# A hybrid decoder step on one core: start-up in halves, two weight splits earlier, and the attention's gates computed token-major beside the value tiles

## The chip, the cores and the metric

The kernel runs on one core of a Trainium2 chip. The metric is the device time of one execution in microseconds, the median of several runs; lower is better. TensorE multiplies (its weight loads are shown as PEld), ScalarE (ACT), VectorE (DVE) and GpSimd (POOL) work on elements, SyncE (SP) issues most of the transfers. Each engine works its own instructions in order and waits on semaphores.

## The reference

576 tokens (512 of a prompt, 8 x 8 sample tokens) pass through two layers of width 1024, in float32. Cut to what matters here:

```python
h = rms_norm(x, norm_g[i, 0])
# layer 0: u = h @ w_pw1 + b; gated; depthwise convolution of 31 taps; layer norm; silu; @ w_pw2
# layer 1: z = h @ w_in  ->  q, six k/v parts, g
gates = jax.nn.sigmoid(g.reshape(B, T, N_KV, N_REP, 3))          # 48 per token
# compressed, selected and windowed attention
return gates[..., 0:1] * o_cmp + gates[..., 1:2] * o_sel + gates[..., 2:3] * o_win
# both layers then:
x = x + rms_norm(m, norm_g[i, 1])
f = squared_relu_mlp(rms_norm(x, norm_g[i, 2]), w_ff1[i], w_ff2[i])
x = x + rms_norm(f, norm_g[i, 3])
gate = jax.nn.sigmoid(x @ w_ple_gate[i] + b_ple_gate[i])
x = x + gate * (p[i] @ w_ple[i])
```

The sample tokens also attend to caches; their compressed keys and values are computed from cache pages (the "compression units" below).

## The kernel before

Activations stand feature-major: `x` is 8 chunks of 128 features by 576 tokens. A `dense` stage computes tiles of 128 output features by 576 tokens. Each float32 product is made of three: high part of the weights by high part of the input, high by low, low by high (`products`, lines 712 to 714, each over two halves of 288 tokens). So every weight block (128 x 2048, two tiles' worth) is split first: ScalarE copies it to `w_hi` (line 1201), GpSimd subtracts to `w_lo` (line 636, `split_weights`). The inputs are split in the same way: ScalarE writes the high part `ha` (`hi_part`, line 1219), VectorE the low part `hb` (`lo_part`, line 1605, a subtraction of two tensors in SBUF). Blocks are loaded by SP in the order of the list `BLOCKS` into two places, and each load waits until its place is free; the order of each engine's instructions is that of the code, written by hand.

In a dense stage the first two tiles run chunk by chunk as the input's parts arrive, the others tile by tile. `W_OF[stage]` is the number of a stage's first block, `FIRST[stage]` that of its first tile; a tile t uses the PSUM banks 2(t % 3) and 2(t % 3) + 1 and waits until tile t - 3 was read.

The places that the change touches, in the order of time:

- Start. x arrives in four transfers, then the constants `con` (identity, the matrix of means, pick, eps) and the parameters. ScalarE squares each chunk, TensorE sums the squares (`stats(0)`, line 782), ScalarE takes the root (`std`, line 1261), VectorE the reciprocal (line 1598), TensorE spreads it (`spread`, line 809). VectorE writes the normed chunk to `sq` (line 1625), from which the parts for stage `pw1` are made. The convolution then runs on VectorE (lines 1715 to 1721) from pw1's tiles on, beside the compression units on TensorE (line 861); TensorE's `mean` (line 894) needs all of it.
- The last compression unit before `pw2` (u = NOW - 1, 16 matmuls): `stats(1)`, the second-layer output of the unit before (`compress_out`, line 880) and `spread(1)` stand between its matmuls.
- Layer 1's projections: `norm_hi("nsa")` and then stage `q`. Its second weight block is split when the first tile is due.
- The gates. A tile `gates` of its own holds 48 features by 576 tokens (line 933); ScalarE's sigmoid writes it to `gates_f`. The value tiles `v_tok` are token-major: 5 tiles of 128 tokens by 256 features, in two parts (lines 947 to 949). Behind them 5 transposes (line 958, `gates_t`) turn the gates, and ScalarE copies them to `gates`. SP loads `w1` over the weights of the first value part, and then `k_kept`.
- The end. The last tile of `gate1` passes ScalarE's sigmoid (line 1320) and VectorE's multiplication and addition (lines 1684 and 1685), and `y` is stored (line 605).

## Time and profile before

| | |
|---|---|
| median of 3 runs | 1762.35 us (1762.0 to 1767.16) |
| profiled execution | 1762.66 us, span 1760.9 us |
| TensorE, matmuls | 1690.1 us busy, 96% of the span |
| VectorE | 757.8 us, 43% |
| ScalarE | 625.0 us, 35% |
| GpSimd | 603.8 us, 34%, of it 453.0 us the weights' low parts (98 of 4624 ns) |
| chain that ended last | 85% TensorE |

The span runs from the first to the last instruction of the profiled execution; its own time has 1.8 us around it. Times in rows are microseconds from the span's start. "Idle before" is how long the engine waited before the instruction, and for whom. PEclk is the clock granted to TensorE: 1.00 is 2.4 GHz, 0.50 is 1.2 GHz, and what lies between is a stretch with both. Matmuls overlap, so their shown length is more than their distance; the pieces of the chain give the distance.

### The profile page before, as it was taken

What the parts mean: (1) busy time and instruction counts of PE and PEld (TensorE: products, weight loads), DVE (VectorE), ACT (ScalarE), POOL (GpSimd) and SP (SyncE); (2) the same over time, 40 slices, a digit from 0 to 9 for tenths busy, and PEclk for the clock granted to TensorE, in tenths of its full rate; (3) what the DMA queues carried; (4) which work ended last, traced back from release to release, by engine and by line L of the source; (5) the groups of instructions that cost most, each with busy time, mean ns of one, the idle gap of its engine ahead of it and who ended that gap; (6) DMA issues with size and microseconds to landing.
All of it is one profiled execution on the core that took longest, in us unless ns stands there. A gap on an engine that the chain in (4) does not pass through costs nothing.

```text
span 1760.9 us, 31103 instructions
## 1 busy us (share of the span) xinstructions
PE 1690.1 (96%) x13335; PEld 1575.6 (89%) x13335; DVE 757.8 (43%) x1101; ACT 625.0 (35%) x972; POOL 603.8 (34%) x286
## 2 busy tenths in 40 slices
PE   6999999999999999998999878999899999999998
PEld 5998879899999999898999545668799999999988
DVE  4999971610312122454054757884340121312252
ACT  4211064432313122344222446874342231313232
POOL 4551323243333333233333004665324343333312
PEclk9999999999999999999999998999899999999999
DMA  8229804133232222052246871001212222222212
GB/s 256 76 94 164 244 28 161 73 123 141 96 122 73 96 72 84 37 192 73 62 128 184 299 247 50 2 1 63 95 49 76 90 76 96 72 96 72 87 58 78
DMA packets 63084, 184.27 MB, mean 105 GB/s; under 512 B 23123, under 2 KB 24291, under 8 KB 48803
## 3 DMA queue, kind: packets, MB, share of 16 engines
q1 hardware_dynamic: 62274, 181.37, 31.4%
q8 instruction: 105, 1.72, 0.4%
q10 hardware_dynamic: 128, 0.88, 0.3%
q14 instruction: 33, 0.26, 0.0%
q0 software_dynamic: 544, 0.03, 0.0%
HBM read 171.22 MB, written 16.45 MB: 107 GB/s over the span
## 4 chain that ended last, share of the span: by engine, by line
PE 85%; DVE 4%; ACT 3%; SPq 2%; DMA 2%; issue 2%; POOL 1%; ACTq 0%; DVEq 0%
PE ps L712 23%; PE ps L714 23%; PE ps L713 22%; PE ps L861 5%; PE ps L1144 2%; PE ps L1134 2%; PE ps L1161 2%; DVE x L1668 1%; POOL w_lo L636 1%; PE ps L980 1%; SPq L555 1%; DMA big<-k_kept 1%; ACT big L1532 1%; SPq L544 1%; PE ps L1027 1%
## 5 line engine op out<-in xcount | busy, mean ns | idle before, releaser
L636 POOL TENSOR_TENSOR w_lo<-w_raw,w_hi 128x2048 fp32r<-128x2048 f32 x98 | 453.0, 4624 | 846.4 <-ACT w_hi L1201 846.4
L712 PE MATMUL ps<-ha,w_hi 128*128 128x288 f32 x1920 | 571.4, 298 | 15.4 <-DVE hb L1676 5.6
L713 PE MATMUL ps<-hb,w_hi 128*128 128x288 f32 x1920 | 567.8, 296 | 0.0
L714 PE MATMUL ps<-ha,w_lo 128*128 128x288 f32 x1920 | 567.6, 296 | 0.0
L712 PEld LDWEIGHTS ps<-ha,w_hi 128*128 128x128 f32 x1920 | 362.2, 189 | 23.7 <-issue 13.8
L713 PEld LDWEIGHTS ps<-hb,w_hi 128*128 128x128 f32 x1920 | 362.6, 189 | 0.0
L714 PEld LDWEIGHTS ps<-ha,w_lo 128*128 128x128 f32 x1920 | 362.5, 189 | 0.0
L712 PE MATMUL ps<-hid_hi,w_hi 128*128 128x288 f32 x1024 | 301.9, 295 | 0.0
L714 PE MATMUL ps<-hid_hi,w_lo 128*128 128x288 f32 x1024 | 301.7, 295 | 0.0
L713 PE MATMUL ps<-hid_lo,w_hi 128*128 128x288 f32 x1024 | 301.6, 295 | 0.0
L1201 ACT ACTIVATE w_hi<-w_raw 128x2048 fp32r<-128x2048 f32 x98 | 186.9, 1907 | 169.9 <-PE ps L714 165.1
L714 PEld LDWEIGHTS ps<-hid_hi,w_lo 128*128 128x128 f32 x1024 | 192.3, 188 | 0.0
L713 PEld LDWEIGHTS ps<-hid_lo,w_hi 128*128 128x128 f32 x1024 | 192.1, 188 | 0.0
L712 PEld LDWEIGHTS ps<-hid_hi,w_hi 128*128 128x128 f32 x1024 | 192.0, 188 | 0.1
L1640 DVE SCALAR_TENSOR_TENSOR sq<-ps,sq_sum 128x576 f32<-128x576 f32 x64 | 48.4, 756 | 283.7 <-PE ps L714 283.6
L1719 DVE SCALAR_TENSOR_TENSOR ps<-big,par,ps 128x512 f32<-128x512 f32 x224 | 148.2, 748 | 0.0
L1651 DVE TENSOR_TENSOR mix<-ps,mix 128x576 f32<-128x576 f32 x48 | 36.4, 758 | 236.8 <-PE ps L714 236.6
L687 POOL TENSOR_SCALAR big<-big,gates 128x128 f32<-128x128 f32 (+3 forms) x128 | 83.6, 667 | 152.6 <-DVE big L1933 152.4
L1287 ACT ACTIVATE sq<-sq 128x576 f32<-128x576 f32 x64 | 43.9, 686 | 253.4 <-DVE sq L1640 189.5
L1605 DVE TENSOR_TENSOR hid_lo<-sq,hid_hi 128x576 fp32r<-128x576 f32 x64 | 64.0, 1000 | 97.9 <-ACT hid_hi L1219 97.9
L1532 ACT ACTIVATE big<-ps,big 128x128 f32<-128x128 f32 (+3 forms) x128 | 66.4, 533 | 24.9 <-DVE big L1925 24.7
L1618 DVE TENSOR_TENSOR sq_sum<-sq_sum,sq 128x576 f32<-128x576 f32 x36 | 30.0, 833 | 73.2 <-ACT sq L1256 72.5
(248 smaller groups left out, 1998.6 us busy)
## 6 DMA issues: line engine op xcount, KB each, us to landing
w_raw<-in_w SPq DMA_DIRECT2D x98, 1024.0 KB, 4.8
ring<-in_sel_pages SPq DMA_DIRECT2D x64, 256.0 KB, 3.9
ring<-in_cmp_pages SPq DMA_DIRECT2D x40, 256.0 KB, 4.4
attn_t<-in_win SPq DMA_DIRECT2D x16, 512.0 KB, 6.9
cmp_hb<-in_cmp_pages SPq DMA_DIRECT2D x16, 256.0 KB, 4.7
big<-in_cmp_pages SPq DMA_DIRECT2D x16, 256.0 KB, 3.9
x<-in_x SPq DMA_DIRECT2D x4, 576.0 KB, 5.5
out_y<-x SPq DMA_DIRECT2D x8, 288.0 KB, 2.1
```

Source lines behind the costliest of these rows:

```text
L636: nc.gpsimd.tensor_tensor(w_lo[j % 2][:, :], w_raw[:, k, :], w_hi[j % 2][:, :].bitcast(F32), ALU.subtract).then_inc(w_ready, 1)
L687: nc.gpsimd.tensor_scalar(rows, rows, rec_p[:, col:col + 1], gates[:, n, gate:gate + 1], ALU.mult, ALU.mult).then_inc(p_scaled, 1)
L712: nc.tensor.matmul(to, wh, chunk(hi, k, a * HT, HT), start=k == 0, stop=False)
L713: nc.tensor.matmul(to, wh, chunk(lo, k, a * HT, HT), start=False, stop=False)
L714: return nc.tensor.matmul(to, wl, chunk(hi, k, a * HT, HT), start=False, stop=k == C - 1)
L861: last = nc.tensor.matmul(ps[:, UNIT_BANK[u], 0:252], w[:, 8 * half + j, :], chunks[:, half:half + 63, at:at + 4], start=half + j == 0, st ...
L1201: nc.scalar.activation(w_hi[j % 2][:, :], w_raw[:, k, :], ACT.Copy).then_inc(w_hi_ready, 1)
L1287: nc.scalar.activation(raw(name, m), raw(name, m), ACT.Square).then_inc(hid_squared, 1)
L1532: last = nc.scalar.activation(p_p[:, i % 4, e, keys], ps[:, 2 * (i % 2) + e, keys], ACT.Exp, bias=nmax_p[:, col:col + 1], accum_out=sum_p[ ...
L1605: nc.vector.tensor_tensor(chunk(lo, k), src, chunk(hi, k).bitcast(F32), ALU.subtract).then_inc(lo_ready, 1)
L1640: nc.vector.scalar_tensor_tensor(halves(r), slot(t), 0.0, halves(sq_sum[:, :]), ALU.max, ALU.mult).then_inc(dve_freed, 1)
L1719: on_way.append(step(nc.vector.scalar_tensor_tensor(to, e, w, sums, ALU.mult, ALU.add)))
```

## The change

Five edits:

1. The constants are laid out anew: matrix of means and eps first (129 columns, a transfer ahead of x, semaphore `mean_in`), the identity last. TensorE sums x's squares as they come, and ScalarE takes the root before it splits weights. The first weight block is loaded, copied and subtracted in halves; stage pw1 starts with the first half, and waits for the second at its fifth chunk. The second block is loaded ahead of the small tables and split on ScalarE behind the fifth chunk's high part (`beside`), on GpSimd as soon as that is done.
2. In the last compression unit `compress_out` and `stats(1)` stand behind 8 matmuls and `spread(1)` behind 12.
3. Block q + 1 is split before `norm_hi("nsa")`.
4. The stages `gates` and `gates_t` are gone. In each of the first five value tiles TensorE first computes 128 tokens by 48 gates into the tile's second bank; ScalarE's sigmoid writes them to `gates` from there.
5. gate1's last tile goes through ScalarE, VectorE and the store in two halves of 288 tokens.

```diff
@@ -62,9 +62,9 @@
-CON, NCON = columns([("ident", P), ("mean", P), ("pick", 4 * P), ("eps", 1), ("cos", T), ("sin", T), ("causal", P),
+CON, NCON = columns([("mean", P), ("eps", 1), ("pick", 4 * P), ("cos", T), ("sin", T), ("causal", P),
...
-                     ("win_add", DT), ("block_no", 16), ("own_e", P)])
+                     ("win_add", DT), ("block_no", 16), ("own_e", P), ("ident", P)])
@@ -73,8 +73,8 @@
-          ("q", C, "A" * C), ("kv_cmp", 4, "A" * 4), ("k_rot", 4, "A" * 4), ("gates", 1, "A"), ("v_tok", 2 * TT, "A" * 2 * TT),
-          ("gates_t", 1, "A"), ("out", C, "A" * C)] + mlp_stages(1)
+          ("q", C, "A" * C), ("kv_cmp", 4, "A" * 4), ("k_rot", 4, "A" * 4), ("v_tok", 2 * TT, "A" * 2 * TT),
+          ("out", C, "A" * C)] + mlp_stages(1)
@@ -471,10 +474,11 @@
+            first, late = CON["pick"][0], CON["cos"][0]
+            sp.dma_start(con[:, 0:first], ext["con"][:, 0:first]).then_inc(mean_in, 16)
...
-            late = CON["cos"][0]
-            sp.dma_start(con[:, 0:late], ext["con"][:, 0:late]).then_inc(consts_in, 16)
+            sp.dma_start(con[:, first:late], ext["con"][:, first:late]).then_inc(consts_in, 16)
@@ -549,8 +553,11 @@
                         rows = ext["w1"] if src == "w1" else ext[src][row]
+                    if i == 0:
+                        sp.dma_start(to[:, 0:WB // 2], rows[:, 0:WB // 2]).then_inc(w0_in, 16)
+                        to, rows = to[:, WB // 2:], rows[:, WB // 2:]
                     sp.dma_start(to, rows).then_inc(block_in[k], 16)
-                if i == 0:
+                if i == 1:
                     for m in range(C):
@@ -600,11 +607,15 @@
-            for m in range(C):
+            for m in range(C - 1):
...
+            sp.wait_ge(x_half, 1)
+            sp.dma_start(out["y"][:, C - 1, 0:HT], x[:, C - 1, 0:HT]).then_inc(stored, 16)
+            sp.wait_ge(x_ready, 6 * C)
+            sp.dma_start(out["y"][:, C - 1, HT:], x[:, C - 1, HT:]).then_inc(stored, 16)
...
-            sp.wait_ge(stored, 16 * (C + NB))
+            sp.wait_ge(stored, 16 * (C + 1 + NB))
@@ -636,11 +647,17 @@
-            split_weights(0, 1)
+            pool.wait_ge(w0_hi_ready, 1)
+            nc.gpsimd.tensor_tensor(w_lo[0][:, 0:WB // 2], w_raw[:, 0, 0:WB // 2], w_hi[0][:, 0:WB // 2].bitcast(F32),
+                                    ALU.subtract).then_inc(w0_ready, 1)
+            pool.wait_ge(w_hi_ready, 1)
+            nc.gpsimd.tensor_tensor(w_lo[0][:, WB // 2:], w_raw[:, 0, WB // 2:], w_hi[0][:, WB // 2:].bitcast(F32),
+                                    ALU.subtract).then_inc(w_ready, 1)
+            split_weights(1, 2)
...
-                split_weights(m + 1, min(m + 2, C))
+                split_weights(max(m + 1, 2), min(m + 2, C))
@@ -663,14 +680,14 @@
-            pool.wait_ge(tile_done, FIRST["gates"] + 1)
+            pool.wait_ge(tile_done, FIRST["v_tok"] + TT)
...
-            pool.wait_ge(act_freed, FREED[FIRST["gates_t"]][1])
+            pool.wait_ge(gates_out, TT)
@@ -714,10 +731,15 @@
-                pe.wait_ge(w_ready, W_OF[stage] + 1)
+                if stage == "pw1":
+                    pe.wait_ge(w0_ready, 1)
+                else:
+                    pe.wait_ge(w_ready, W_OF[stage] + 1)
...
+                    if stage == "pw1" and k == C // 2:
+                        pe.wait_ge(w_ready, 1)
@@ -744,6 +766,8 @@
+                        if stage == "gate1" and (m, a) == (C - 1, 0):
+                            last.then_inc(half_done, 1)
@@ -810,8 +834,9 @@
+            pe.wait_ge(mean_in, 16)
+            stats(0)
             pe.wait_ge(consts_in, 32)
-            stats(0)
             spread(0)
@@ -852,10 +877,10 @@
-                        if (u, half, j) == (NOW - 1, 0, 4):
+                        if (u, half, j) == (NOW - 1, 1, 0):
+                            compress_out(u - 1)
...
-                        elif (u, half, j) == (NOW - 1, 1, 2):
-                            compress_out(u - 1)
+                        elif (u, half, j) == (NOW - 1, 1, 4):
@@ -925,15 +950,6 @@
-            t = FIRST["gates"]
-            slot_free(t)
-            for a in range(2):
-                for k in range(C):
-                    for w, h in ((wg_hi, ha), (wg_lo, ha), (wg_hi, hb)):
-                        last = nc.tensor.matmul(slot(t)[0:48, a, :], w[:, 48 * k:48 * k + 48], chunk(h, k, a * HT, HT),
-                                                start=k == 0 and (w, h) == (wg_hi, ha), stop=k == C - 1 and h is hb)
-            last.then_inc(tile_done, 1)
-
@@ -943,22 +959,17 @@
                     to = ps[:, 2 * (t % 3), 0:256]
+                    if part == 0:
+                        for k in range(C):
+                            for h, w in ((ha, wg_hi), (ha, wg_lo), (hb, wg_hi)):
+                                nc.tensor.matmul(ps[:, 2 * (t % 3) + 1, 0:48], chunk(h, k, i * P, P), w[:, 48 * k:48 * k + 48],
+                                                 start=k == 0 and (h, w) == (ha, wg_hi), stop=k == C - 1 and h is hb)
                     for k in range(C):
...
                     last.then_inc(tile_done, 1)
-
-            t = FIRST["gates_t"]
-            slot_free(t)
-            pe.wait_ge(act_freed, FREED[FIRST["gates"]][1])
-            for i in range(TT):
-                rows = P if i < PT else NS
-                last = nc.tensor.transpose(ps[0:rows, 2 * (t % 3), 48 * i:48 * i + 48], gates_f[:, i * P:i * P + rows],
-                                           tab("ident")[0:48, 0:48])
-            last.then_inc(tile_done, 1)
-
@@ -1223,12 +1234,14 @@
-            def norm_hi(name, count, last_reader=None):
+            def norm_hi(name, count, last_reader=None, beside=None):
...
                     hi_part(name, k, raw(name, k), (raw_ready, count + k + 1))
+                    if beside is not None and k == C // 2:
+                        beside()
@@ -1316,6 +1329,14 @@
+                    if (layer, m) == (1, C - 1):
+                        act.wait_ge(half_done, 1)
+                        nc.scalar.activation(mix[:, m, 0:HT], slot(FIRST["gate1"] + m)[:, 0, :], ACT.Sigmoid,
+                                             bias=pcol("b_ple", C * layer + m)).then_inc(gate_half, 1)
+                        tile(f"gate{layer}", m)
+                        nc.scalar.activation(mix[:, m, HT:], slot(FIRST["gate1"] + m)[:, 1, :], ACT.Sigmoid,
+                                             bias=pcol("b_ple", C * layer + m)).then_inc(act_freed, 1)
+                        continue
@@ -1327,10 +1348,14 @@
                 square(0, m, x[:, m, :])
-            split_weight(0)
+            act.wait_ge(mean_in, 16)
+            std(0)
+            act.wait_ge(w0_in, 16)
+            nc.scalar.activation(w_hi[0][:, 0:WB // 2], w_raw[:, 0, 0:WB // 2], ACT.Copy).then_inc(w0_hi_ready, 1)
+            act.wait_ge(block_in[0], LOADED[0])
+            nc.scalar.activation(w_hi[0][:, WB // 2:], w_raw[:, 0, WB // 2:], ACT.Copy).then_inc(w_hi_ready, 1)
+            norm_hi("conv", 0, beside=lambda: split_weight(1))
             act.wait_ge(consts_in, 32)
-            std(0)
-            norm_hi("conv", 0)
             act.wait_ge(wg_in, 32)
@@ -1405,6 +1430,7 @@
             std(5)
+            split_weight(W_OF["q"] + 1)
             norm_hi("nsa", RAW_OF["nsa"], FIRST["ple0"])
@@ -1426,22 +1452,16 @@
-            act.wait_ge(tile_done, FIRST["gates"] + 1)
-            nc.scalar.activation(halves(gates_f), slot(FIRST["gates"])[0:48], ACT.Sigmoid).then_inc(act_freed, 1)
...
+                if part == 0:
+                    nc.scalar.activation(gates[0:rows, i, :], ps[0:rows, 2 * (t % 3) + 1, 0:48], ACT.Sigmoid).then_inc(gates_out, 1)
...
-            t = FIRST["gates_t"]
-            act.wait_ge(tile_done, t + 1)
-            for rows, i, n in ((P, 0, PT), (NS, PT, 1)):
-                last = nc.scalar.activation(gates[0:rows, i:i + n, :], ps[0:rows, 2 * (t % 3), 48 * i:48 * (i + n)].rearrange(
-                                                "p (i c) -> p i c", c=48), ACT.Copy)
-            last.then_inc(act_freed, 1)
@@ -1680,6 +1700,16 @@
+                    if (layer, m) == (1, C - 1):
+                        for a, tokens in enumerate((slice(0, HT), slice(HT, T))):
+                            if a == 0:
+                                dve.wait_ge(gate_half, 1)
+                            else:
+                                dve.wait_ge(act_freed, FREED[FIRST["gate1"] + m][1])
+                            after(step(nc.vector.tensor_tensor(mix[:, m, tokens], mix[:, m, tokens], emb[:, m, tokens], ALU.mult)))
+                            nc.vector.tensor_tensor(x[:, m, tokens], x[:, m, tokens], mix[:, m, tokens], ALU.add).then_inc(
+                                x_half if a == 0 else x_ready, 1)
+                        continue
@@ -1805,6 +1835,7 @@
+                    dve.wait_ge(gates_out, TT)
```

Line numbers move by 10 to 31 in the changed kernel: 1201 is 1212 there, 1219 is 1230, 1256 is 1269, 1261 is 1274, 712 is 729.

ScalarE's instructions at the start, before (`big<-x` are the squares, `ha<-sq` the high parts of the eight chunks):

```order
L1256 ACTIVATE big<-x 128x576 x8
L1201 ACTIVATE w_hi_50<-w_raw 128x2048
L1261 ACTIVATE rstd_q<-ps,con 128x144
L1219 ACTIVATE ha<-sq 128x576 x8
L1335 ACTIVATE wg_hi<-w_gates 128x384
L1201 ACTIVATE w_hi_52<-w_raw 128x2048
```

and in the changed kernel:

```order
L1269 ACTIVATE big<-x 128x576 x8
L1274 ACTIVATE rstd_q<-ps,con 128x144
L1354 ACTIVATE w_hi_50<-w_raw 128x1024
L1356 ACTIVATE w_hi_50<-w_raw 128x1024
L1230 ACTIVATE ha<-sq 128x576 x5
L1212 ACTIVATE w_hi_52<-w_raw 128x2048
L1230 ACTIVATE ha<-sq 128x576 x3
```

The root moved ahead of the first block's copy, now in two halves, and the second block's copy moved between the fifth and the sixth high part; GpSimd's subtractions follow the copies.

ScalarE's instructions ahead of stage q, before (`big<-ps,c_vec` belongs to a compression unit, the last row is q's first tile):

```order
L1261 ACTIVATE rstd_q<-ps,con 128x144
L1219 ACTIVATE ha<-sq 128x576 x8
L1356 ACT_TABLE_LOAD
L1356 ACTIVATE big<-ps,c_vec 128x252
L1201 ACTIVATE w_hi_52<-w_raw 128x2048
L1418 ACTIVATE big<-ps 128x576
```

and in the changed kernel:

```order
L1274 ACTIVATE rstd_q<-ps,con 128x144
L1212 ACTIVATE w_hi_52<-w_raw 128x2048
L1230 ACTIVATE ha<-sq 128x576 x8
L1381 ACT_TABLE_LOAD
L1381 ACTIVATE big<-ps,c_vec 128x252
L1444 ACTIVATE big<-ps 128x576
```

The copy of block q + 1 moved ahead of the eight high parts.

TensorE's instructions where the first value tile begins its value products, before (`wg_hi` and `wg_lo` are the parts of the gates' weights; the first three rows are the last chunk of the tile `gates`):

```order
L933 MATMUL ps<-ha,wg_hi 48x288
L933 MATMUL ps<-ha,wg_lo 48x288
L933 MATMUL ps<-hb,wg_hi 48x288
L947 MATMUL ps<-w_hi_50,ha 128x256
L948 MATMUL ps<-w_lo_51,ha 128x256
L949 MATMUL ps<-w_hi_50,hb 128x256
```

and in the changed kernel:

```order
L965 MATMUL ps<-wg_hi,ha 128x48
L965 MATMUL ps<-wg_lo,ha 128x48
L965 MATMUL ps<-wg_hi,hb 128x48
L968 MATMUL ps<-w_hi_50,ha 128x256
L969 MATMUL ps<-w_lo_51,ha 128x256
L970 MATMUL ps<-w_hi_50,hb 128x256
```

The gates' matmuls have changed sides (the tokens are now the stationary operand), and 24 of them stand ahead of each of the first five value tiles, where 48 stood once.

## Rows read from the trace of the kernel before

**Rows 1.** The page, section 4: the chain that ended last, shares by engine.
```profile
PE 85%; DVE 4%; ACT 3%; SPq 2%; DMA 2%; issue 2%; POOL 1%; ACTq 0%; DVEq 0%
```

**Rows 2.** Timeline of the start: start us, length us, engine, line, tiles, [idle before].
```profile
10.73 3.73 PE L782 MATMUL ps<-big,con 128*32 128x144 f32 x64 [10.73 <-DMA par<-in_par]
...
13.42 1.91 ACT L1201 ACTIVATE w_hi<-w_raw 128x2048 fp32r<-128x2048 f32 x1 [3.02 <-DMA w_raw<-in_w]
...
15.24 0.36 ACT L1261 ACTIVATE rstd_q<-ps,con 128x144 f32<-128x144 f32 x1
...
15.48 4.52 POOL L636 TENSOR_TENSOR w_lo<-w_raw,w_hi 128x2048 fp32r<-128x2048 f32 x1 [14.26 <-ACT w_hi L1201]
...
17.73 1.54 DVE L1625 SCALAR_TENSOR_TENSOR sq<-x,par,ps 128x576 f32<-128x576 f32 x2 [0.94 <-PE ps L809]
...
19.30 1.32 DVE L1605 TENSOR_TENSOR hb<-sq,ha 128x576 fp32r<-128x576 f32 x1
...
20.76 0.58 PE L712 MATMUL ps<-ha,w_hi 128*128 128x288 f32 x1 [3.07 <-DVE hb L1605]
...
36.40 0.40 PE L712 MATMUL ps<-ha,w_hi 128*128 128x288 f32 x1 [1.07 <-POOL w_lo L636]
```

**Rows 3.** VectorE's timeline and the chain (start us, us, what) near 1204.
```profile
1204.10 1.19 DVE L1605 TENSOR_TENSOR ha<-attn_t,hid_lo 128x576 fp32r<-128x576 f32 x1 [0.56 <-ACT hid_lo L1219]
...
1204.68 5.01 POOL w_lo L636
```

**Rows 4.** Timeline at the mean and at the last compression unit.
```profile
229.22 0.26 DVE L1702 TENSOR_SCALAR big<-big,par 128x64 f32<-128x64 f32 x1
...
230.38 1.24 PE L894 MATMUL ps<-sq_sum,con 128*128 128x288 f32 x4
...
246.79 4.54 POOL L636 TENSOR_TENSOR w_lo<-w_raw,w_hi 128x2048 fp32r<-128x2048 f32 x1 [9.57 <-ACT w_hi L1201]
...
251.79 0.76 DVE L1605 TENSOR_TENSOR hb<-sq,ha 128x576 fp32r<-128x576 f32 x1 [0.65 <-PE ps L861]
```

**Rows 5.** Timeline around q; last a window: us, busy PE, PEld, DVE, ACT, POOL, PEclk, DMA, GB/s.
```profile
805.09 0.38 ACT L1261 ACTIVATE rstd_q<-ps,con 128x144 f32<-128x144 f32 x1 [1.51 <-PE ps L782]
...
809.05 0.76 DVE L1605 TENSOR_TENSOR hb<-sq,ha 128x576 fp32r<-128x576 f32 x1
...
821.88 9.07 POOL L636 TENSOR_TENSOR w_lo<-w_raw,w_hi 128x2048 fp32r<-128x2048 f32 x2 [24.50 <-ACT w_hi L1201]
...
826.52 0.58 PE L712 MATMUL ps<-ha,w_hi 128*128 128x288 f32 x1 [3.54 <-issue]
...
826.00:830.00 4.00, 3.48 (x15) 3.51 (x16) 0.00 (x0) 0.28 (x1) 4.00 (x2) 0.57 0.61 215
```

**Rows 6.** Chain pieces, groups by line, timeline, and one window, of matmuls and loads.
```profile
918.85 6.30 PE ps L933 x48
...
925.15 0.12 PE ps L947
...
125.69 3.46 PE ps L823 x32
...
972.51 7.36 PE L1009 MATMUL ps<-k_cmp_p,big 128*128 128x64 f32 x64 [0.57 <-ACT k_cmp_p L1465]
...
939.57 0.34 SPq L552 DMA_DIRECT2D w<-in_w  x1
...
942.70 0.56 SPq L595 DMA_DIRECT2D big<-k_kept  x1
...
955.11 1.09 PE L967 MATMUL ps<-big,qbd 128*64 128x64 f32 x30 [0.76 <-DMA big<-k_kept]
...
130.00:132.00 2.00, 2.00 (x7) 1.59 (x6) 1.97 (x4) 0.00 (x0) 2.00 (x1) 0.51 0.34 61
```

**Rows 7.** Timeline of the end, ScalarE and VectorE.
```profile
1755.95 0.74 ACT L1320 ACTIVATE mix<-ps,par 128x576 f32<-128x576 f32 x1 [5.61 <-PE ps L714]
...
1756.73 0.76 DVE L1684 TENSOR_TENSOR mix<-mix,emb 128x576 f32<-128x576 f32 x1 [4.80 <-ACT mix L1320]
```

More of the change, by code:

```diff
@@ L286, in program @@
         wg_lo = sb("wg_lo", [P, C * 48], F32R)
-        gates_f = sq_sum[0:48, :]
         rope_tmp = big[:, at:at + 2 * T].rearrange("p (c t) -> p c t", t=T)
@@ L386, in program @@
         tables_in = sem("tables_in")
+        mean_in = sem("mean_in")
+        w0_in, w0_hi_ready, w0_ready = sem("w0_in"), sem("w0_hi_ready"), sem("w0_ready")
+        half_done, gate_half, x_half = sem("half_done"), sem("gate_half"), sem("x_half")
         x_in = [sem(f"x_in{i}") for i in range(4)]
@@ L432, in program @@
         gate_moved = sem("gate_moved")
+        gates_out = sem("gates_out")
         c_mm, c_there = sem("c_mm"), sem("c_there")
```

## The prediction, made before the changed kernel was run

> **What bounds the kernel now.** I read the chain of waits first. Eighty-five per cent of it is TensorE, mostly the three product lines 712 to 714 [rows 1]. So a microsecond counts only where TensorE stops, where its products become dearer, or behind its last product. Then I read the timeline at the five places that the diff touches. In each the reader is to find what ends TensorE's wait, and what runs on VectorE and GpSimd at that moment.
>
> One pattern decides two of these places. VectorE's `hb<-sq,ha` subtraction reads two tensors in SBUF. Undisturbed it takes about 0.75 us. At 19.30 it takes 1.32 and ends at 20.62, 0.62 after GpSimd's w_lo subtraction ends at 20.00 [rows 2]; the one that starts at 809.05, with GpSimd idle, takes 0.76 [rows 5]. The one at 1204.10 ends 0.6 after GpSimd's multiplication, and GpSimd's next operation, ready at that moment, takes 5.01 instead of some 4.6 [rows 3]. So a low-part subtraction on VectorE stands until a running split on GpSimd is over, and gets its turn before the next one. Operations that read PSUM (`sq<-x,par,ps`, 17.73) run on. Each "split earlier" in this change moves 4.6 us of GpSimd work onto such subtractions.
>
> **The start.** Statistics begin at 10.73, when the last constant is in, and end at 14.46. The root waits for ScalarE until 15.24; 2.49 later VectorE writes the first sq, and dense pw1 starts at 20.76. The second pair of tiles starts at 36.40 after 1.07 of waiting for w_lo, so the first pair ended at 35.33 [rows 2].
> In the changed kernel the statistics follow the squares. The last x, some 0.3 later for the small transfer ahead of it, is squared by about 10.8, the root starts at 11.2, so sq(0) at 11.2 + 2.49 = 13.7. The first weight block was copied by ScalarE from 13.42 (landed just before); its first half should be there at about 12.1. Copy 1.0, subtraction 4.52 / 2 = 2.3: GpSimd is busy 13.15 to 15.45. lo(0) gets its turn at 15.5 and ends at 16.1, where dense pw1 starts: 4.6 earlier. GpSimd's second half then holds lo(1) until 18.4, which the cold matmuls hide.
> The price comes at the fifth chunk. A lo part follows each 1.4 us, so hi(4) ends at 22.0; the new copy of block 1 takes ScalarE until 23.9, GpSimd subtracts from 23.95 to 28.5, and lo(5) waits until 29.1. TensorE has finished chunk 4 by 25.7 to 27: it stands 2 to 3.4 us. Three chunks of 1.6 us remain, so the first pair ends at 33.9, or at 35.5 if the clock falls in that gap. Block 1 is ready, the wait of 1.07 is gone, and pair two starts at 33.9 to 35.5 instead of 36.40: 0.9 to 2.5 saved. I take 1.6.
> This reaches the layer. The convolution on VectorE ends at 229.48, 0.9 before TensorE begins the mean that needs it at 230.38 [rows 4]; it starts from the same pair, so it moves by nearly the same amount, and neither holds the other for more than a few tenths.
>
> **The statistics inside the last compression unit.** GpSimd's split of the second pw2 block runs from 246.79 to 251.33, and lo(0) starts at 251.79 [rows 4]. The new order puts the second-layer output ahead of the statistics and only four matmuls between these and the spread, so the factors come about 1.5 us sooner, but that split stays where it was or comes 0.5 later, and lo(0) must wait for its end, so to 251.9. What remains is a shorter distance to lo(1). I take 0.5, between 0 and 1.
>
> **The block q+1 split early.** TensorE waits 3.54 us at 826.52, until the first of GpSimd's two splits from 821.88 is done. In the window around its end the granted clock is 0.57, mostly the 1.2 GHz level: 15 matmuls in 3.48 us, where 26 fit at 0.133 [rows 5], so 1.5 are lost. The wait costs 3.54 and 1.5, 5.0 in all. Moved behind the root at 805.09, the copy runs 805.5 to 807.4, hidden, and GpSimd from 807.45 to 812.05: over lo(0), which now starts at 809.05. It will end at 812.65 instead of 809.81; q starts 2.5 later. Left are 2.5, or 1.0 if the clock falls in this gap too. I take 1.8.
>
> **The end.** The sigmoid takes 0.74, the multiplication 0.76 and the addition the same [rows 7]. For half the tokens each is about half, with a fixed part of some 0.1: 0.3 less on each; the last store has half the bytes. 1.2 saved, between 0.9 and 1.4.
>
> **The gates.** They took 6.30 us for 48 matmuls, 0.131 each [rows 6]. Their transposes cost nothing: after them TensorE waits another 0.76 at 955.11 for k_kept. The new form is 5 tiles x 8 chunks x 3 = 120 matmuls, each with 128 stationary columns and 48 moving ones. Bounds: the value products with 128 stationary and 256 moving columns follow each other by 0.120. The compression's constant, 128 stationary columns and ONE moving, took 3.46 for 32: 0.108. The prompt's compressed scores, 128 stationary and 64 moving, took 7.36 for 64: 0.115 [rows 6]. From 256 moving columns to one the price hardly changes, so the stationary side sets it. I take 0.110, 13.2 us in all, against 6.3: 6.9 lost, within 6.7 and 8.1.
> The Trainium skill has a rule that would say otherwise ("TensorE: Matmul & The Clock Gate", back-to-back issue gap): for 1 to 64 moving columns a gap of about 60 cycles, 25 ns; by it the 120 would be an estimated 3 us, and the gates a gain of 3.3. The same page gives loading as columns over 1.2, 107 ns for 128, by which the gates cost 6.5 more. The row with one moving column sides with the second.
> Does anything hide it? The load of w1 is issued at 939.57, when the first five value tiles are done, since it overwrites their weights; k_kept's load is issued behind it at 942.70 and lands 12.4 later, which ends the wait at 955.11 [rows 6]. A value tile takes 24 x 0.120 = 2.88, so the first five ended 14.4 after the gates. They now end 5 x (2.64 + 2.88) = 27.6 after 918.85, at 946.4 instead of 939.5, so the load, its landing and all behind them move by 6.9. Gates ready earlier release the small transfers, which are not late. The additional waits (qbd's clearing behind part 0, its copies) end by 949.
>
> **The sum.** +6.9 - 1.6 - 0.5 - 1.8 - 1.2 = +1.8 us. The profiled execution took 1762.66 with a span of 1760.9, and the runs' median is 1762.35; so 1764.
>
> **The rivals.**
> *Clock.* The gates' tiles use 48 columns per 0.11 us. Around the one-column matmuls the granted clock fell to 0.51 (130 to 132) [rows 6]. If it falls in the new tiles, each fall costs, as at 826.52, about 1.5; up to four fit. Against it: the 64-column scores ran at a steady 0.115 for 7.4 us in a row. Two falls give 1767, four 1770. From three falls on it is slower than the bound.
> *Cheap short matmuls.* If moving columns set the price, 120 x 0.120 x 48/256 = 2.7, so the gates gain 3.6 and the total is -8.7: 1753.7. Only the overlap of loads with other work speaks for it; the one-column row is against it. It decides (3.5 more gained than the other terms' 5.1, hence 1757) once a matmul takes under 0.051 us: 120 x 0.051 = 6.1, the gates at -0.2.
> *No hold by GpSimd.* If lo parts pass the splits, because ScalarE's copy comes a little later and VectorE is first each time, the start saves 4.6 + 1.07 = 5.7 less what the convolution does not follow, say 4.5, the middle 2, q 5.0: 6.9 - 4.5 - 2 - 5.0 - 1.2 = -5.8, 1756.6. The holds of [rows 2, 3] speak against it.
> *Part of the gains doesn't come* (cold after both gaps, middle 0): +6.9 - 0.9 - 0 - 1.0 - 0.9 = +4.1, 1766.4: the upper end of my own case.
>
> **How the numbers follow.** A measurement of this kernel tells about 0.3%, 5.3 us, from no change: faster below 1757, slower above 1767.6. My case (1760 to 1767) 0.62; clock 0.20, of which about 0.15 lies above 1767.6; cheap matmuls 0.08; no hold 0.10, half of it below 1757. With 0.03 more for both edges of my case: faster 0.12, same 0.70, slower 0.18. The range 1757.5 to 1770 leaves out the cheap matmuls and the worst of the clock.
>
> **What the new profile would show.** Dense pw1 starting at 16 to 17 us; a wait of TensorE of 2 to 3.4 us for `hb` inside its first pair, with GpSimd's split above it; pair two at 34 to 35.5. The wait of 3.54 gone, one of some 2.5 for `hb` before q. Five value tiles at 5.5 us each, the first part ending 6.9 later relative to its start, and k_kept's wait moved with it. The last VectorE pair at 0.4 each. I am wrong if the 48-column matmuls are spaced well under 0.1 us, if the clock dips there, or if no low part ends 0.6 behind a split.

## The result, and the profile of the changed kernel

| | before | changed |
|---|---|---|
| median | 1763.51 us (11 runs) | 1771.36 us (11 runs, 1768.91 to 1774.91) |
| profiled execution | 1762.66 us, span 1760.9 | 1771.62 us, span 1769.8 |

The ratio is 1.0042, with a 95% interval from 1.0032 to 1.0053: 7.4 us slower (5.6 to 9.3). I had forecast 1764 and a range up to 1770. The profiled execution shows 8.9 us of span more. In ratios below, 0.1% is 1.8 us, and what stands in brackets behind a ratio is its 95% interval. The runs of one kernel spread over 4 to 17 us, so a ratio of medians of 6 to 12 of them is good to 2 to 4 us, and a trace tells where the time went in one execution.

The chain's shares by engine (the page, section 4), answering to [rows 1]:

```profile
PE 87%; DVE 5%; ACT 4%; issue 1%; DMA 1%; POOL 1%; SPq 0%; ACTq 0%; DVEq 0%
```

The timeline of the start, answering to [rows 2] (L806 are the statistics, L729 is `pw1`'s first product line):

```profile
10.40 1.03 PE L806 MATMUL ps<-big,con 128*32 128x144 f32 x16 [0.38 <-ACT big L1269]
11.56 0.38 ACT L1274 ACTIVATE rstd_q<-ps,con 128x144 f32<-128x144 f32 x1 [0.64 <-PE ps L806]
...
16.02 2.34 POOL L654 TENSOR_TENSOR w_lo<-w_raw,w_hi 128x1024 fp32r<-128x1024 f32 x1
16.20 2.78 DVE L1625 TENSOR_TENSOR hb<-sq,ha 128x576 fp32r<-128x576 f32 x1
...
19.13 0.58 PE L729 MATMUL ps<-ha,w_hi 128*128 128x288 f32 x1 [4.53 <-DVE hb L1625]
...
25.10 4.61 POOL L647 TENSOR_TENSOR w_lo<-w_raw,w_hi 128x2048 fp32r<-128x2048 f32 x1 [6.73 <-ACT w_hi L1212]
...
25.62 4.70 DVE L1625 TENSOR_TENSOR hb<-sq,ha 128x576 fp32r<-128x576 f32 x1 [0.34 <-ACT ha L1230]
...
30.37 0.40 PE L729 MATMUL ps<-ha,w_hi 128*128 128x288 f32 x1 [1.15 <-DVE hb L1625]
...
35.27 0.30 PE L729 MATMUL ps<-ha,w_hi 128*128 128x288 f32 x1
```

GpSimd's second half began 0.18 before lo(0) was ready and held it until 18.98, 0.62 behind its own end. The split of block 1 held lo(5) until 30.32. Pair two starts at 35.27 instead of 36.40.

The last compression unit and `pw2`: timeline, then a window (columns as in [rows 5]), answering to [rows 4]:

```profile
246.17 4.52 POOL L647 TENSOR_TENSOR w_lo<-w_raw,w_hi 128x2048 fp32r<-128x2048 f32 x1 [10.16 <-ACT w_hi L1212]
...
249.52 1.79 DVE L1625 TENSOR_TENSOR hb<-sq,ha 128x576 fp32r<-128x576 f32 x1 [0.96 <-ACT ha L1230]
...
251.46 0.37 PE L729 MATMUL ps<-ha,w_hi 128*128 128x288 f32 x1 [3.12 <-DVE hb L1625]
...
252.00:256.00 4.00, 4.00 (x21) 4.00 (x20) 4.00 (x7) 3.84 (x7) 0.00 (x0) 0.57 0.01 4
```

The low part was ready 2.3 earlier and stood until GpSimd was done. TensorE, with less work left beside it, was idle for 3.12 us, and then ran mostly at the 1.2 GHz level.

The same window before, where it had waited 0.94, at full clock:

```profile
252.00:256.00 4.00, 3.18 (x22) 2.97 (x23) 3.32 (x6) 3.91 (x6) 0.00 (x0) 1.00 0.01 4
```

The timeline ahead of stage `q`, answering to [rows 5]:

```profile
807.27 4.52 POOL L647 TENSOR_TENSOR w_lo<-w_raw,w_hi 128x2048 fp32r<-128x2048 f32 x1 [9.96 <-ACT w_hi L1212]
...
808.98 3.44 DVE L1625 TENSOR_TENSOR hb<-sq,ha 128x576 fp32r<-128x576 f32 x1
```

The gates: pieces of the chain (SPq L559 is the issue of `w1`'s load), then windows, answering to [rows 6]:

```profile
916.20 2.59 PE ps L965 x24
...
921.75 2.59 PE ps L965 x24
...
928.79 2.59 PE ps L965 x24
...
935.84 2.59 PE ps L965 x24
...
941.39 2.59 PE ps L965 x24
...
946.98 0.34 SPq L559
...
950.24 12.20 DMA big<-k_kept
962.48 1.15 PE ps L978 x32
```
```profile
922.00:926.00 4.00, 4.00 (x30) 4.00 (x31) 1.44 (x1) 3.58 (x4) 2.11 (x1) 0.80 0.15 32
926.00:930.00 4.00, 4.00 (x31) 4.00 (x29) 3.97 (x3) 0.48 (x2) 2.44 (x1) 0.77 0.01 4
930.00:934.00 4.00, 4.00 (x26) 4.00 (x26) 3.95 (x6) 0.00 (x0) 0.00 (x0) 0.66 0.00 0
```

A block of 24 gate matmuls takes 2.59, 0.108 each. From block to block the distances are 5.55, 7.04, 7.05 and 5.55: twice the clock fell in the value products behind a block, for 1.5 us each. The load of `w1` is issued at 946.98, 30.8 after the first gate product, where it was 20.7 (939.57 behind 918.85). K_kept's wait ends at 962.48, 46.3 after that product, where it was 36.3.

TensorE's waits in the page stage (the sample tokens' attention to the selected pages; 1002 to 1062), timeline:

```profile
1014.15 0.33 PE L1120 MATMUL ps<-big,sq 64*32 64x64 f32 x4 [4.20 <-issue]
...
1058.50 0.33 PE L1120 MATMUL ps<-big,sq 64*32 64x64 f32 x4 [3.42 <-issue]
```

In the kernel before, the long one of them stood elsewhere, and a second took 1.09 at 1018.67:

```profile
1027.49 0.26 PE L1109 MATMUL ps<-big,sq 64*32 64x64 f32 x4 [3.09 <-issue]
```

The end, answering to [rows 7]:

```profile
1766.09 0.50 ACT L1337 ACTIVATE mix<-ps,par 128x288 f32<-128x288 f32 x1 [2.69 <-PE ps L731]
...
1766.63 0.46 DVE L1709 TENSOR_TENSOR mix<-mix,emb 128x288 f32<-128x288 f32 x1 [2.24 <-ACT mix L1337]
```

Placing the same instruction of both traces side by side gives an account of the profiled 8.9 us: start -1.2 (at the mean), last compression unit +1.1, stage q -2.6, gates to k_kept +10.0, page stage with the prompt's attention behind it +3.5, layer 1's MLP -0.7, end -1.2. By these rows the four other edits bring 3.9 together.

### The profile page after: what moved, and what is told of

The parts are those of the page before. It is cut to its first block, busy times and chain, and to the rows that moved or that the text cites. A ratio compares the mean times of both kernels' runs of the same rounds, so it can differ in the third digit from the quotient of the medians.

```text
span 1769.8 us, 31253 instructions
## 1 busy us (share of the span) xinstructions
PE 1701.6 (96%) x13402; PEld 1584.7 (90%) x13402; DVE 764.9 (43%) x1103; ACT 624.9 (35%) x976; POOL 603.1 (34%) x287
## 4 chain that ended last, share of the span: by engine, by line
PE 87%; DVE 5%; ACT 4%; issue 1%; DMA 1%; POOL 1%; SPq 0%; ACTq 0%; DVEq 0%
PE ps L729 23%; PE ps L731 23%; PE ps L730 22%; PE ps L886 6%; PE ps L1145 2%; PE ps L1155 2%; PE ps L1172 2%; DVE hb L1625 1%; DVE x L1688 1%; PE ps L1038 1%; PE ps L991 1%; PE ps L965 1%; DMA big<-k_kept 1%; ACT w_hi L1212 1%; ACT big L1552 1%
## 5 line engine op out<-in xcount | busy, mean ns | idle before, releaser
L647 POOL TENSOR_TENSOR w_lo<-w_raw,w_hi 128x2048 fp32r<-128x2048 f32 x97 | 448.2, 4621 | 834.1 <-ACT w_hi L1212 834.1
L729 PE MATMUL ps<-ha,w_hi 128*128 128x288 f32 x1920 | 571.0, 297 | 18.0 <-DVE hb L1625 11.3
L729 PEld LDWEIGHTS ps<-ha,w_hi 128*128 128x128 f32 x1920 | 362.1, 189 | 26.1 <-issue 18.2
L729 PE MATMUL ps<-hid_hi,w_hi 128*128 128x288 f32 x1024 | 301.9, 295 | 0.0
L729 PEld LDWEIGHTS ps<-hid_hi,w_hi 128*128 128x128 f32 x1024 | 192.0, 187 | 0.1
```

What stands on the lines that cost most here:

```text
L647: nc.gpsimd.tensor_tensor(w_lo[j % 2][:, :], w_raw[:, k, :], w_hi[j % 2][:, :].bitcast(F32), ALU.subtract).then_inc(w_ready, 1)
L729: nc.tensor.matmul(to, wh, chunk(hi, k, a * HT, HT), start=k == 0, stop=False)
```

## The experiments

### Parts of the change, and the length of TensorE's stream

`gates_only` is the kernel before with edit 4 alone; `four_moves` is the changed kernel with the gates as before.

> The kernel before with edit 4 (the gates) alone. My reading of the changed kernel: 120 matmuls at 0.108 instead of 48 at 0.131, plus two falls of the clock of 1.5 us each in the value products that follow a gates block, plus 0.4, is +10.0 us at the wait for k_kept; behind it the selected-page stage loses another 3.5 us, because TensorE's instruction stream is 133 longer and its blocks of 256 instructions end at other places. Sum +13.5, so about 1777. The rival says that the clock fell, and the page stage lost, by chance of that execution or through another of the five edits: then the gates alone cost 6.7 to 7.5, about 1770.5.

> The changed kernel with the gates as before (a tile and transposes of their own), the other four edits kept. From the two traces: start -1.2, middle +1.1, block q+1 -2.5, end -1.3, so -3.9 us, about 1759.5, with the selected-page stage as in the kernel before (its stream is 2 instructions longer). If instead the four edits have a part in what the page stage lost, that stage is 3 us longer and the time about 1763.

Measured: gates_only 1775.34 us, ratio 1.0063 (1.0046 to 1.0080), +11.1 us; four_moves 1760.74, 0.9982 (0.9968 to 0.9996), -3.2 us. The two add up to 7.9, beside the measured 7.4. In gates_only the blocks start 7.04, 7.04, 7.05 and 5.56 apart: three falls. A fourth is in the fifth tile, whose block starts at 946.79 and whose value products run to 953.85 (the last row below is a window in them). The load of `w1` is issued there, 33.8 behind the first gate product, and k_kept's wait ends 49 behind it. This trace is of the slowest of the kernel's six executions, 1780.75 us, so its four falls need not be typical:

```profile
920.10 2.59 PE ps L943 x24
927.14 2.59 PE ps L943 x24
934.18 2.61 PE ps L943 x24
...
941.23 2.59 PE ps L943 x24
...
969.13 1.15 PE ps L956 x32
```
```profile
950.00:954.00 4.00, 4.00 (x23) 4.00 (x22) 0.00 (x0) 0.13 (x2) 0.10 (x1) 0.57 0.00 0
```

The next two change no work. They ask whether TensorE's stalls in the page stage are waits for its own instructions, fetched in blocks of 256 (the "block theory" in what follows). Behind a product of the layer-0 MLP stands an instruction of TensorE's sequencer:

```diff
 for k in range(C):
     last = products(m, k, a)
+    if layer_pad(stage, m, k, a):    # the first 135 (121) of them
+        pe.sem_inc(pads, 1)
```

> The kernel before with 135 semaphore increments that nobody waits for, one behind each of 135 products of TensorE in the layer-0 MLP. They do no work; they make TensorE's instruction stream 135 longer, as long as that of the changed kernel, ahead of the attention. If TensorE's stalls of 3 to 4 us in the selected-page stage are waits for the next block of 256 instructions, they move to where the changed kernel has them: a stall of some 4 us at the last four value products of b = 2 and one of 3.4 at b = 6, and the stage takes 3 to 4.7 us more: about 1767. If they come from the page transfers, or from the later arrival of k_kept, the stalls stay at 1017 and 1024 us and the time at 1763.5. If the increments cost issue time themselves, the MLP grows by a few us and the page stage does not.

> The changed kernel with 121 of the same increments. Its stream is then 135 + 121 = 256 longer than that of the kernel before at the attention, so the ends of the instruction blocks stand where they stood before. With the block theory the two stalls of 4.2 and 3.4 us go and one of about 3 and one of 1 come back: 3 to 4 us less, about 1768. If transfers cause them, nothing changes: 1771.4.

Measured: before_pad135 1765.9, ratio 1.0011 (0.9998 to 1.0025); after_pad121 1771.26, 1.0042 (1.0027 to 1.0056). The positions are as the block theory says. In the kernel before, 126 matmuls and their 126 loads, 252 instructions beside a few waits, stand between its two stalls. TensorE's timeline of before_pad135, with the stalls on the changed kernel's products (L1120 is the same line in both):

```profile
1014.97 0.26 PE L1120 MATMUL ps<-big,sq 64*32 64x64 f32 x4 [3.10 <-issue]
1058.44 0.33 PE L1120 MATMUL ps<-big,sq 64*32 64x64 f32 x4 [4.52 <-issue]
```

and of after_pad121, where one stall is left, on the products where the kernel before had its 3.09 (L1128 is L1109 there):

```profile
1039.65 0.26 PE L1128 MATMUL ps<-big,sq 64*32 64x64 f32 x4 [3.91 <-issue]
```

And in the changed kernel the transfers of 1011 to 1013 us, inside its stall, hold one packet of 16 KB of the instruction queue (q8) among a full load of pages:

```profile
q1 hardware_dynamic: 395, 0.76, 99.0%
q8 instruction: 1, 0.02, 3.1%
```

So the stall is a wait for instructions, and the length of the stream places it. But the time is not where I had it: by the ratios after_pad121 is not 3 us faster than the changed kernel. With one stall fewer it waits more for pages. The waits of the stage by cause, in the changed kernel and then in after_pad121:

```profile
PE ps L1120 <- issue: 7.6, 2, 4.2
...
PE ps L1038 <- DMA ring<-in_sel_pages: 1.7, 1, 1.7
```
```profile
PE ps L1046 <- DMA ring<-in_sel_pages: 6.1, 2, 4.6
PE ps L1128 <- issue: 3.9, 1, 3.9
```

In its profiled execution the stage, from the prompt's first compressed score product to the prompt's first score product behind the pages, is still 5.1 us shorter (93.5 against 98.6). A third fall of the clock in the gates' tiles and an arrival 0.9 later there take part of it back. The eighteen traces show how loosely the stage's length follows the stalls' places. In the six kernels whose stream is 133 to 135 longer it took 95.7 to 102.2, on average 98.2. In the twelve others it took 93.5 to 100.2, on average 95.3, all but one of them 96.0 or less. That is 2.9 us in the mean, with an overlap. Before_pad135's 102.2 is from an execution 6.8 us above its kernel's median.

### The gate products dealt out

```diff
-                    if part == 0:
-                        for k in range(C):
-                            for h, w in ((ha, wg_hi), (ha, wg_lo), (hb, wg_hi)):
...
                     for k in range(C):
+                        if part == 0:
+                            for h, w in ((ha, wg_hi), (ha, wg_lo), (hb, wg_hi)):
...
                         nc.tensor.matmul(to, chunk(ha, k, i * P, P), wh[:, 256 * k:256 * k + 256], start=k == 0, stop=False)
```

`gates_mixed` has it on the kernel before with edit 4; `mixed_pad123` adds 123 increments; `after_mixed` has it on the changed kernel, and `after_mixed_old_mid` leaves edit 2 out as well.

> The kernel before with the gates edit alone, and the gate products dealt out: three in front of each chunk's three value products, instead of 24 in front of the tile. The same 120 matmuls. In the three traces with gates blocks, two or three of the value tiles behind a block ran at the lower clock and took 4.44 us instead of 2.95. Theory: the block of 2.6 us, in which the weight loads set the pace and few columns move, brings the clock down; mixed finely, each tile takes 2.6 + 2.95 = 5.55 us without a fall, the gates cost 6.7 in place of 10 to 13, and the time is 1764 + 6.7 + about 2 for the page stage = 1772.5, against 1775.3 with blocks. Rival: the mean share of columns over a tile counts, not the block; then the clock falls as often, or more evenly, and the time stays at 1775.

> The mixed gates (the kernel before with 120 gate products dealt out among the value products) with 123 semaphore increments of TensorE in the MLP: 133 + 123 = 256, so instruction blocks end where they ended before. Block theory: the stalls at the last four value products of b = 2 and b = 6 go, one of about 4 us at b = 3 or so remains, and the page stage takes 94 to 96 us instead of 98 to 102: 1770.0 - 3 = 1767. If the position of the blocks does not matter on the whole, 1770.

> The changed kernel, all five edits, with the gate products dealt out among the value products. Clock theory: the two or three falls behind the gates blocks (1.5 us each) go and nothing else moves, so 1771.4 - 3 to 4.5, about 1767.5, with the time from the first gate product to the wait for k_kept near 42 us instead of 46. Rival: the falls only moved to other places, 1771.

> As the one above, with the order in the last compression unit as in the kernel before. In the traces with the edit (3 of 3) TensorE waits 3.1 us ahead of pw2 and works at the lower clock behind it, and the products from pw2's first to the next unit's output take 9.6 us instead of 8.5; so without it 1.1 us less, about 1766.4. Rival: the edit gives an earlier start of pw2 in other executions, and the two kernels are equal.

Measured: gates_mixed 1770.03 us, ratio 1.0046 (1.0028 to 1.0064); mixed_pad123 1770.98, 1.0035 (1.0019 to 1.0051); after_mixed 1770.56, 1.0038 (1.0020 to 1.0055); after_mixed_old_mid 1768.59, 1.0032 (1.0014 to 1.0050). None of the four traces has a fall of the clock in the five tiles; of the fifteen tiles with a block in front, nine have one. The issue of `w1`'s load in the chain of gates_mixed, and windows:

```profile
947.37 0.34 SPq L555
```
```profile
922.00:926.00 4.00, 4.00 (x37) 4.00 (x36) 0.00 (x0) 0.71 (x1) 0.00 (x0) 1.00 0.81 292
926.00:930.00 4.00, 4.00 (x37) 4.00 (x36) 1.93 (x1) 2.97 (x4) 2.72 (x1) 1.00 0.08 16
930.00:934.00 4.00, 4.00 (x37) 4.00 (x37) 3.97 (x4) 0.49 (x2) 1.84 (x1) 1.00 0.01 4
```

Its first gate product is at 919.74, so the load of `w1` is issued 27.63 behind it, and so it is in all four traces: 6.9 more than the 20.7 of before. With blocks it is 30.8, 32.3 and 33.8 (two, three and four falls), so a fall costs 1.5. K_kept's wait ends at 961.83, 42.1 behind the first gate product; in after_mixed (921.09 and 963.37) 42.3: 6 us more than the 36.3 of before, since k_kept's load also landed in 11.2 to 11.4 us instead of 12.4. The blocks cost 10 to 13 there. The medians see less of it: by the ratios gates_only to gates_mixed is 3.0 us, the changed kernel to after_mixed 0.7, each with an uncertainty of about 4. The local effect is shown; how much of it reaches the end is not. Mixed_pad123 is 1.9 us faster than gates_mixed by its ratio, again within 4. By the ratios edit 2 costs 1.1 us here (after_mixed to after_mixed_old_mid), also not clear of its uncertainty.

### The start, the last compression unit, and GpSimd's hold

`start_only` and `mid_only` are the kernel before with edit 1 and edit 2 alone; `three_moves` has edits 1, 3 and 5.

> The kernel before with the start-up edit alone: pw1's second pair at 35.2 instead of 36.4, so -1.2 at the first compression column (124.3). Of it nothing arrives where TensorE then reaches the mean at 226 and VectorE's last operation ahead of the second mean falls together with GpSimd's split of pw2's first block; over the executions -0.5, about 1763. Rival: the gain arrives whole, 1762.3, or the hold makes it a loss, 1765.

> The kernel before with the edit in the last compression unit alone. Pw2 starts 22.3 us behind the mean as before, since GpSimd's split holds lo(0) in either order; TensorE waits about 3.1 us ahead of it, and the first products run at 0.24 us: +1.1, about 1764.6. Rival: as I predicted, -0.5, 1763.

> The changed kernel without the gates edit and without the edit in the last compression unit; the start, block q + 1 and the end are kept. From the traces: -1.2, -2.5, -1.3, so -5.0 us, 1759, about 1 us less than with the compression-unit edit, because TensorE then waits 0.9 ahead of pw2 and not 3.1, and its clock doesn't fall behind that wait. Rival: that edit is neutral (it also lets the factors come sooner); then the time is that of the four moves, 1760.7, and pw2 starts no later than with it.

Measured: start_only 1762.86, ratio 0.9997 (0.9986 to 1.0008), -0.5 us; mid_only 1765.41, 1.0008 (0.9995 to 1.0021), +1.4; three_moves 1759.04, 0.9979 (0.9965 to 0.9993), -3.7, so only 0.5 below four_moves, the same kernel with edit 2. In mid_only TensorE again waits 3.1 us ahead of pw2 and then loses clock:

```profile
255.53 0.37 PE L715 MATMUL ps<-ha,w_hi 128*128 128x288 f32 x1 [3.12 <-DVE hb L1608]
```
```profile
255.00:259.00 4.00, 3.48 (x19) 3.51 (x20) 4.00 (x7) 3.94 (x6) 0.00 (x0) 0.73 0.01 4
```

What can take the start's gain is in the trace of three_moves. Its compression units ran at full clock between 140 and 160 us, where the kernel before shows 0.83, so TensorE came to the mean at 225.80, 4.6 earlier. There VectorE's last small operation met GpSimd's split:

```profile
227.91 4.58 DVE L1752 TENSOR_SCALAR big<-big,par 128x64 f32<-128x64 f32 x1
```
```profile
227.95 4.49 POOL L647 TENSOR_TENSOR w_lo<-w_raw,w_hi 128x2048 fp32r<-128x2048 f32 x1 [9.90 <-ACT w_hi L1226]
```
```profile
232.64 2.26 PE L919 MATMUL ps<-big,con 128*128 128x288 f32 x4 [5.60 <-DVE big L1752]
```

In the changed kernel it took 0.25, and the split began 3.4 later. The eighteen traces sort by that distance: begun 0.02 or 0.04 ahead of the split (before_pad135, three_moves) it took 4.57 and 4.58; begun 1.6 behind the split's start (mid_only, after_mixed, mixed_pad123) 2.93 to 2.95; 0.07 ahead or earlier, in the other thirteen, 0.25 or 0.26. So a few hundredths decide over 4 us. The five profiled executions in which it was held lie 1.4 to 6.8 us above the medians of their kernels, and of the thirteen others only two lie more than 1.1 above. That makes this a likely source of the spread of the runs; the executions without a trace can't show it.

`q_ahead` copies block q + 1 on ScalarE ahead of the root, `lo_first` makes GpSimd's second half wait for lo(0), both on three_moves; `best_start` is q_ahead with the second block's copy behind the eighth high part; `best_all` adds the last edit here, and `mean_split` is that edit alone on the kernel before:

```diff
 # q_ahead, on ScalarE
+            split_weight(W_OF["q"] + 1)
             std(5)
-            split_weight(W_OF["q"] + 1)
 # lo_first, on GpSimd, ahead of the second half
+            pool.wait_ge(lo_ready, 1)
 # best_start, on ScalarE
-                    if beside is not None and k == C // 2:
+                    if beside is not None and k == C - 1:
                         beside()
 # mean_split, on ScalarE
-                if u == LAST_K - 1:
-                    split_weight(W_OF["pw2"])
             for m in range(C):
                 act.wait_ge(centred, m + 1)
+                if m == 0:
+                    split_weight(W_OF["pw2"])
```

> As the three moves, with the split of block q + 1 one step earlier still: ScalarE copies it ahead of the root (std 5), not behind it. Theory (GpSimd's split holds VectorE's low parts): the root comes 0.5 us later, but GpSimd is done at about 810.2 instead of 811.8, so lo(0) ends at 810.8 instead of 812.4 and stage q starts 1.5 us earlier than in the three moves: about 1757.5. Rival (lo(0) waits for its own input or VectorE's queue, not for GpSimd): q starts 0.5 us later, 1759.5.

> As the three moves, with GpSimd's second half of the first block waiting for VectorE's first low part. In the changed kernel that half started at 16.02, 0.2 us before lo(0) could, and lo(0) took 2.78 us instead of 0.76. Theory: lo(0) now ends at about 17.0 and dense pw1 starts at 17.1 instead of 19.1; lo(5) is still held by the split of block 1, now until about 28.3, so the first pair gains 2 us: about 1757. Rival: the later second half makes TensorE wait at the fifth chunk or the later splits take it back; then the start gains nothing and it stays at 1759.

> Start, block q + 1 (copied ahead of the root) and end as in the last study, with the copy of the second weight block on ScalarE behind the eighth high part instead of the fifth. Theory: the fifth to eighth chunk of the first pair waited for lo(5), held by GpSimd's split of block 1 from 25.1 to 29.7 us; with that split behind the last low part TensorE no longer stops at the sixth chunk (30.4 in every kernel so far, however early pw1 starts), and pair two starts at about 34.0 instead of 35.3, when the split of block 1 is done. Of it 1.3 us at most can reach the end: 1755.9 - 1.3 = 1754.6. Rival: the split of block 1 is then the last to come and pair two starts at 35 or later, with no gain; or the 1.3 us are lost again at the layer norm's mean.

> As the one above, with the split of pw2's first block moved behind the first centred chunk. In the kernels whose TensorE came to the mean early (226 us: three moves, four moves, the padded kernel before) VectorE's last operation ahead of the second mean, 128 x 64, started within 0.05 us of GpSimd's split of that block and took 4.57 instead of 0.26 us, or waited for it less. Theory: this hold takes back what the start gains; without it pw2 starts 22.3 us behind the mean in every execution, and the time is 1 to 3 us below that of best_start, about 1752.5, and nearer together. Rival: the operation was slow by itself; then nothing changes, or ScalarE's squares come 1.9 us later and cost it.

> The kernel before with the split of pw2's first block behind the first centred chunk, and nothing else. In the profiled execution that split started at 232.65, behind the mean, so there it changes nothing; if in part of the executions it holds VectorE ahead of the second mean, the median falls by 1 to 2 us to about 1761.5 and the slowest executions go. Rival: no execution of the kernel before is held there, or ScalarE's later squares cost as much: 1763.

Measured: q_ahead 1755.93, 0.9960 (0.9944 to 0.9976); lo_first 1762.0, 0.9992 (0.9982 to 1.0001); best_start 1755.27, 0.9942 (0.9919 to 0.9964); best_all 1758.22, 0.9965 (0.9946 to 0.9984); mean_split 1766.54, 1.0011 (0.9994 to 1.0028). GpSimd and VectorE in q_ahead:

```profile
802.76 4.53 POOL L647 TENSOR_TENSOR w_lo<-w_raw,w_hi 128x2048 fp32r<-128x2048 f32 x1 [8.07 <-ACT w_hi L1226]
```
```profile
806.53 1.38 DVE L1645 TENSOR_TENSOR hb<-sq,ha 128x576 fp32r<-128x576 f32 x1
```

The split ends at 807.29 and lo(0) at 807.91, 0.62 later; it took 1.38 instead of 3.44. The same split, moved ahead of the root, holds less, and TensorE waits 0.46 us for lo(0) where it waits 2.51 in three_moves: the hold is shown. In lo_first lo(0) took 0.76 and pw1 began at 17.48, but TensorE then reached the sixth chunk early and stood for lo(5), still held by block 1:

```profile
30.43 0.40 PE L730 MATMUL ps<-ha,w_hi 128*128 128x288 f32 x1 [2.81 <-DVE hb L1646]
```

The clock fell behind that wait (0.84 and 0.73 in the two windows of 4 us from 29 us on), and pair two started at 36.85, later than before. Best_start removes that hold, and pair two starts at 34.35, as expected within 0.4. My edit at the mean was wrong: moved to 231.79 in best_all, the split held VectorE's first addition of squares (2.63 instead of 0.75), and so it did in mean_split; +1.9 us (-1.1 to 4.9) there. Best_start has the lowest median: 10.2 us (6.3 to 14.3) below the kernel before by its ratio. Q_ahead's 7.1 (4.2 to 9.9) is not clearly apart from it.

## Why the prediction failed

- **The gates, +6.9.** The price of a matmul was right, 0.108 measured in place of 0.110, and so was the distance: dealt out, the five tiles took 27.63 us to the load of `w1`, where I had 27.6, and that is 6.9 more than before. The step that failed is "so the load, its landing and all behind them move by 6.9" with the bounds "within 6.7 and 8.1": the term had no fall of the clock in it, which I kept as a rival with 0.20, and nothing for the page stage behind it. All three traces with the products in blocks have falls of 1.5 in the five tiles: the changed kernel two, after_pad121 three, gates_only four. At k_kept the term was 10 to 13 in them; gates_only's median has 11.1 (8.1 to 14.1) for the whole edit. My argument against it, 64-column scores at a steady 0.115 for 7.4 us, was one sample, and I had read its spacing and not what followed. The rival alone would not have met the time either: it says 1767 for two falls.
- **The Trainium skill's two rules.** With 48 moving columns a matmul took 0.108, not 0.025. The Trainium skill ("TensorE: Matmul & The Clock Gate", LDWEIGHTS) gives the load of a stationary operand as its columns over 1.2, an estimated 107 ns for 128, and the trace agrees. Its 25 ns (back-to-back issue gap) are given for a matmul by itself, without the load that each product here has; I should not have set them against a stream of both. The small products of the page stage undercut both: there 64 matmuls with 32 stationary columns (by that rule an estimated 27 ns) and 64 moving ones, each with its load, took 1.03 us in the kernel before, 0.016 each.
- **The last compression unit, -0.5.** Mis-signed in the traces, +1.1; the ratios say 1.4 (-0.9 to 3.7) in mid_only, 0.5 and 1.1 in the two other comparisons, none clear of zero. I saw that lo(0) would stand until GpSimd's end, but not that TensorE's own work, moved ahead of the statistics, had been what kept it busy there. In each of the five traces with the edit it waits 3.1 instead of 0.9 and runs at a lower clock behind it; in none of the thirteen others is there a fall.
- **The start, -1.6.** -1.2 at the first compression column; lo(0) missed its turn by 0.18 us (pw1 began at 19.1, not 16.1), while TensorE's wait inside the first pair was 1.15 instead of 2 to 3.4, since it began later. What sets pair two's start is lo(5), ready at 30.3 where I had 29.1: in lo_first `pw1` began 1.65 earlier and its sixth chunk at 30.43 all the same. The convolution moved along, as I said; what I had not looked at is what GpSimd does when TensorE reaches the mean earlier. By start_only's ratio 0.5 arrives at the end (-1.4 to 2.5).
- **Block q + 1, -1.8.** -2.6 in the trace; no run has this edit alone, nor the one at the end. The hold is as predicted (lo(0) until 812.42, predicted 812.65), and the wait of 3.54 is gone, which the profile had put down to "issue". TensorE waits 2.51 for lo(0), and the clock stayed at its full level behind that wait.
- **The end, -1.2.** -1.2 in the trace: ScalarE's half takes 0.50 and VectorE's 0.46.
- **Not in the sum: the page stage.** The profiled execution lost 3.5 us there and in the prompt's attention behind it. The stalls' places follow the length of the stream. What that costs is open: the traces' averages are 2.9 apart, and the three comparisons by ratio give 1.9 and 1.9 us in this direction and 0, each with an uncertainty of 2.5 to 4.

The medians of the two parts, +11.1 for the gates and -3.2 for the rest (I had -5.1), give 7.9, beside the measured 7.4. So of the 5.6 us that I missed, some 4 are the gates' term with all behind it, and the rest are gains that came smaller. The first is clear of its uncertainty of 3 us, the second, 1.9, is not. In the profiled execution it is 3.1 for the two falls, 3.5 for the page stage and 1.2 for the smaller gains, less 0.7 in the MLP. How much the falls alone are worth at the end stays open, since the medians give 3.0 and 0.7 for dealing the products out.

## What to carry to other kernels

Price a change of operand sides by the stationary columns, and then look at the clock of the dense products behind the short ones. Here dealing the short products out among the long ones removed the falls in four of four traces, although the medians don't clearly show the gain. When work is moved ahead on an engine that holds another one's operations, look for every operation which it will then meet, also a hundred microseconds later. And work of the bounding engine that fills a wait should stay in it: moving it out turned a wait of 0.9 us into one of 3.1, with a fall of the clock behind it in five of five traces.

## What was not expected of the hardware

- VectorE's one-input `TENSOR_SCALAR` on 128 x 64 elements in SBUF was held as well: 4.58 us instead of 0.25 when it began 0.04 us before GpSimd's split, by the profile. Not only subtractions of two tensors stand.
- TensorE's instructions come in packets of 16 KB. The kernel before moved 105 packets on q8 for its 13335 matmuls and as many loads, an estimated one for each 254 instructions, and so did the nine others with a stream of about its length; the eight with a longer one moved 106. In a stage of very short matmuls with the transfer engines full, the engine waits mostly 3 to 4.5 us for one. Its place moves with the count of instructions ahead: 135 increments put two stalls exactly where the changed kernel had them. The Trainium skill ("Runtime: NRT & Kernel Launch", Instruction fetch mechanics) tells of blocks of 256 instructions whose crossing is mostly hidden; the stalls agree with the block, and are not hidden here.
- 135 semaphore increments between dense products cost TensorE nothing that the trace shows: from the layer-0 MLP's first product to the sum of squares behind it, 418.23 us without them and 418.24 with them.
